# ScalarE issues the transfers of the own tokens' x and of the table of columns; SyncE keeps those of the weights

## Chip, cores and metric

The kernel runs on all 8 NeuronCores of one Trainium2 chip, with no exchange between them. The time is the device time of the slowest core, in microseconds (us). Each core has five engines with queues of their own (TensorE, VectorE, ScalarE, GpSimd, SyncE), and 16 DMA engines that serve the transfers which any of them issues. In the rows, PE is TensorE, PEld its weight loads, DVE VectorE, ACT ScalarE, POOL GpSimd and SP SyncE; a "q" behind a name is the engine's queue where it issues transfers.

## Reference

One encoder layer on 512 tokens of width 2048, in float32: RMSNorm, causal attention with 4 heads of 256 and a forget gate, residual, RMSNorm, SwiGLU with 5632 hidden columns, residual, and a last RMSNorm.

```python
h = _rmsnorm(x, norm_mix)
proj = h @ w_in                      # q, k, v, forget logits
cum = cumsum(log_sigmoid(f_logit))
p = softmax(where(s <= t, q.k / sqrt(256) + cum_t - cum_s, -inf))
x = x + (p @ v) @ w_out
h = _rmsnorm(x, norm_ffn)
x = x + (silu(g) * u) @ w_down       # g, u = h @ w_gate_up
return _rmsnorm(x, final_norm)
```

## The kernel before

Each core computes 64 of the 512 tokens from end to end and reads all weights itself: 165 tiles of 1 MB (128 partitions x 2048 float32) in the order of their use, 177 MB of traffic with the rest. The tiles go into `raw`, 20 slots of 1 MB. A list `LOADS`, worked out ahead, says in which sequence they come and which tile each one replaces; four of its entries are the turned x of all 512 tokens (`xT`), which stay longer. SyncE works through this list: before a load it waits until TensorE has used the tile that it replaces (`unit_used`), then until the load three places earlier has landed (`WINDOW` is 3), and issues. So at most three of these transfers are under way.

Two small inputs stand outside the list. `x_own` is the core's own 64 tokens, turned: 512 KB into `res` (128 partitions x 4 KB), counted by `own_in`. `cols` is a table of the gains, the gate's weights and its bias: 58 KB into `cols_sb` (128 partitions x 464 bytes), counted by `cols_in`. SyncE issues `cols` (L252) and `x_own` (L253) ahead of its loop (weights at L268, turned x at L266, the masks at L257).

Who waits for the two at the start:

- ScalarE squares `res` (L343, L344) once `own_in` is there. Its queue begins with the load of its function table, and then these squares.
- VectorE waits for `cols_in` and for constants of GpSimd, then forms `of_group` (L555) and the gate's weights times the gain, `gate_w` (L557, which raises `gate_v`).
- TensorE's first instruction waits for `gate_v`, then it sums the squares (L705, in `sum_squares`), waiting for ScalarE's squares quarter by quarter.
- GpSimd sets constants, waits for `cols_in` and `own_in`, and forms gain times x in four products (L307, in `gain`), which TensorE takes as the operand of the query products (L693, in `products`).

After the query products come the keys (L780 in `keys`), turned and multiplied into x to give scores (L817), the gate, softmax, the weighing of x by the probabilities (L912), the value products (L921, in `value`), the output projection, and the two halves of SwiGLU; the projections use `products` (L693) and `fold_rows` (L699).

Of the kernel before, what the change touches and what calls it, by code (L numbers as in the profile page):

```python
# [101 lines left out]
def fox_layer(nc, x_by_quarter, x_turned, x_own, cols, masks, weights, out):  # L102
    with ExitStack() as ctx:
        def sb(name, shape, dt=F32):
            return ctx.enter_context(nc.sbuf_tensor(name, shape, dt))

        def sem(name):
            return ctx.enter_context(nc.semaphore(name))
# [12 lines left out]
        res = sb("res", [P, ND, TOK])  # L121
# [19 lines left out]
        cols_sb = sb("cols_sb", [P, COLS])  # L141
# [17 lines left out]
        def flat(ap):  # L159
            return ap.rearrange("p a b -> p (a b)")  # L160
# [52 lines left out]
        cols_in, own_in, masks_in, out_done = sem("cols_in"), sem("own_in"), sem("masks_in"), sem("out_done")  # L213
# [29 lines left out]
        @block.sync  # L243
        def _(sp):
            def until_used(load):
                kind, n = load
                if kind == "w":
                    sp.wait_ge(unit_used, 2 * RANK[load] + 2)
                else:
                    sp.wait_ge(x_back, PER_CHUNK * (n + 1))  # L250

            sp.dma_start(cols_sb[:], cols).then_inc(cols_in, 16)  # L252
            sp.dma_start(flat(res[:, :, :]), x_own).then_inc(own_in, 16)  # L253
            for at, load in enumerate(LOADS):
                kind, n = load
                if load == ("w", PER_CHUNK):
                    sp.dma_start(masks_sb[:], masks).then_inc(masks_in, 16)  # L257
                if BEFORE[load] is not None:
                    until_used(BEFORE[load])

                if at >= WINDOW:
                    landed = LOADS[at - WINDOW]
                    sp.wait_ge(slot_in[SLOT[landed]], 16 * LANDINGS[landed])
                slot = SLOT[load]
                if kind == "xT":
                    sp.dma_start(raw[:, slot, :], x_turned[n]).then_inc(slot_in[slot], 16)  # L266
                elif n < TILES - 1:
                    sp.dma_start(raw[:, slot, :], weights[n]).then_inc(slot_in[slot], 16)  # L268
                else:
                    for part, landed in ((slice(0, UNIT), slot_in[slot]), (slice(UNIT, TILE), last_in)):  # L270
                        sp.dma_start(raw[:, slot, part], weights[n][:, part]).then_inc(landed, 16)
            for c in range(0, CHUNKS, 2):
                sp.wait_ge(scaled, c // 2 + 1)
                sp.dma_start(out[:, c * 256:(c + 1) * 256], wide[:, c * 256:(c + 1) * 256]).then_inc(out_done, 16)
            sp.wait_ge(out_done, 16 * CHUNKS)
# [60 lines left out]
        def _(act):  # L336
            def square(norm, c):
                if norm == 0:
                    act.wait_ge(own_in, 16)
                else:  # L340
                    act.wait_ge(added, CHUNKS * (norm - 1) + c + 1)
                if c == 0:
                    nc.scalar.activation(squares_ring[:, ND * TOK:], res[:, 0, :], ACT.Square).then_inc(squared, 1)  # L343
                nc.scalar.activation(quarter(squares, c), four_of(res, c), ACT.Square).then_inc(squared, 1)  # L344
# [48 lines left out]
            def take_ph(k):  # L393
                act.wait_ge(weighed, k + 1)

                if k >= 4:
                    act.wait_ge(unit_used, V0 + k - 3)
                nc.scalar.activation(ph[:, k % 4, :], ps[:, PH[k % 4], 0:H * TOK], ACT.Copy,  # L398
                                     scale=gain_mix[:, k:k + 1]).then_inc(ph_ready, 1)

            for c in range(CHUNKS):
                square(0, c)

# [276 lines left out]
        def _(pe):  # L680
# [91 lines left out]
            def keys(r):  # L772

                _, pair, c = JOBS[r]
                pe.wait_ge(q_ready, pair + 1)
                bank, u = job_bank(r), K0 + 2 * (2 * c + pair)
                landed(u)
                for e in range(2):
                    for b in range(2):
                        ins = nc.tensor.matmul(ps[half(b), bank, :], e_stat[:, 4 * pair + 2 * b + e, :],  # L780
                                               block_of(u + b, e, BANK), start=e == 0, stop=e == 1,
                                               skip_group_check=True)
                    ins.then_inc(unit_used, 1)

            def turn_k(r):
                _, pair, c = JOBS[r]
                pe.wait_ge(rows_taken, r + 1)

                if r >= 2:
                    kind, pair_before, _ = JOBS[r - 2]  # L790
                    if kind == "q":
                        pe.wait_ge(q_ready, pair_before + 1)
                    else:
                        pe.wait_ge(k_ready, r - 2 - pair_before)
                for n in range(PER_CHUNK):
                    ins = nc.tensor.transpose(ps[:, FOLD[r % 2], n * P:(n + 1) * P], rows[:, r % 2, n * P:(n + 1) * P],  # L796
                                              ident[:])
                ins.then_inc(rows_turned, 1)
# [287 lines left out]
```

## Time and profile before

| | |
|---|---|
| median of 3 runs | 544.73 us (541.97, 544.73, 565.02) |
| profiled execution | 546.27 us, its span on the slowest core 544.0 us |
| spans of the eight cores | 540.0 to 544.0 us |
| busy share on the slowest core | TensorE 81%, ScalarE 12%, VectorE 8%, GpSimd 2% |
| traffic | 177.99 MB, mean 327 GB/s over the span |
| chain that ended last | DMA 57%, TensorE 40%, ScalarE 1%, VectorE 1% |

The span runs from the first to the last instruction on a core; the time of the execution is that of the slowest core with what lies around the span. The chain is followed back from the last instruction to whatever released it.

### The profile page before, as it was taken

What the parts mean: (1) busy time and instruction counts of PE and PEld (TensorE: products, weight loads), DVE (VectorE), ACT (ScalarE), POOL (GpSimd) and SP (SyncE); (2) the same over time, 40 slices, a digit from 0 to 9 for tenths busy, and PEclk for the clock granted to TensorE, in tenths of its full rate; (3) what the DMA queues carried; (4) which work ended last, traced back from release to release, by engine and by line L of the source; (5) the groups of instructions that cost most, each with busy time, mean ns of one, the idle gap of its engine ahead of it and who ended that gap; (6) DMA issues with size and microseconds to landing.
All of it is one profiled execution on the core that took longest, in us unless ns stands there. A gap on an engine that the chain in (4) does not pass through costs nothing.

```text
span 544.0 us, 5081 instructions; the slowest of 8 cores (540.0 to 544.0 us)
## 1 busy us (share of the span) xinstructions
PE 442.2 (81%) x2104; PEld 190.0 (35%) x2104; DVE 44.8 (8%) x85; ACT 66.1 (12%) x127; POOL 13.2 (2%) x30
## 2 busy tenths in 40 slices
PE   5999999999999999999767667766766676666774
PEld 5223434777745444343222222222221121221222
DVE  0034312222010000000000000000000000000002
ACT  2033311311111201101000010000010000000001
POOL 4000000000001000000000000000000000000000
PEclk9999999999999999999999999999999999999999
DMA  8999999999999999999999999999999999999993
GB/s 235 338 339 329 338 343 346 326 341 337 311 314 332 335 342 334 341 331 329 335 351 340 336 334 334 343 339 327 328 334 331 343 342 332 339 334 337 339 335 117
DMA packets 25366, 177.99 MB, mean 327 GB/s; under 512 B 2944, under 2 KB 3456, under 8 KB 3968
## 3 DMA queue, kind: packets, MB, share of 16 engines
q1 hardware_dynamic: 25056, 177.41, 97.4%
q8 instruction: 17, 0.28, 0.2%
q10 hardware_dynamic: 288, 0.26, 0.1%
q14 instruction: 5, 0.04, 0.0%
HBM read 177.14 MB, written 0.52 MB: 327 GB/s over the span
## 4 chain that ended last, share of the span: by engine, by line
DMA 57%; PE 40%; ACT 1%; issue 1%; DVE 1%; DVEq 0%; SPq 0%
DMA raw<-weights 56%; PE ps L693 15%; PE ps L817 5%; PE ps L912 5%; PE ps L780 3%; PE ps L921 3%; PE ps L699 2%; PE ps L705 2%; PE ps L892 1%; DMA res<-x_own 1%; PE ps L796 1%; PE ps L808 1%; PE ps L725 1%; DVE xb L547 0%; ACT rows L371 0%
## 5 line engine op out<-in xcount | busy, mean ns | idle before, releaser
L693 PE MATMUL ps<-raw,h 128*64 128x512 f32 x768 | 181.9, 608 | 42.0 <-DMA raw<-weights 41.1
L693 PE MATMUL ps<-raw,aT 128*64 128x512 f32 x352 | 85.0, 603 | 42.9 <-DMA raw<-weights 42.5
L693 PEld LDWEIGHTS ps<-raw,h 128*64 128x64 f32 x768 | 51.0, 138 | 150.4 <-issue 81.3
L693 PEld LDWEIGHTS ps<-raw,aT 128*64 128x64 f32 x352 | 22.5, 136 | 99.3 <-DMA raw<-weights 50.8
L699 PEld LDWEIGHTS ps<-fold,rows 128*128 128x128 f32 x248 | 30.1, 191 | 25.7 <-issue 23.2
L467 ACT ACTIVATE rows<-ps,root 128x512 f32<-128x512 f32 x22 | 15.1, 687 | 177.2 <-PE ps L693 177.2
L699 PE MATMUL ps<-fold,rows 128*128 128x64 f32 x248 | 34.2, 281 | 0.8 <-ACT rows L368 0.8
L912 PE MATMUL ps<-h,xb 128*128 128x256 f32 x128 | 29.5, 384 | 0.8 <-DVE h L624 0.8
L817 PE MATMUL ps<-raw,qk 128*128 128x512 f32 x64 | 29.9, 605 | 0.0
L912 PEld LDWEIGHTS ps<-h,xb 128*128 128x128 f32 x128 | 23.7, 190 | 6.3 <-issue 3.3
L661 DVE TENSOR_TENSOR aT<-ps,wide 128x256 f32<-128x256 f32 x11 | 4.7, 425 | 221.2 <-PE ps L699 221.2
L780 PE MATMUL ps<-raw,e_stat 128*64 128x512 f32 x64 | 17.0, 656 | 0.9 <-ACT e_stat L375 0.9
L817 PEld LDWEIGHTS ps<-raw,qk 128*128 128x128 f32 x64 | 11.3, 189 | 17.0 <-issue 16.2
L705 PE MATMUL ps<-ones,squares_ring 128*128 128x1 f32 x64 | 11.1, 301 | 6.4 <-ACT squares_ring L344 6.4
L921 PE MATMUL ps<-raw,squares_ring 128*64 128x256 f32 x128 | 15.4, 385 | 0.0
L693 PE MATMUL ps<-raw,e_stat 128*64 128x512 f32 x64 | 14.6, 598 | 0.3 <-ACT e_stat L449 0.3
L705 PEld LDWEIGHTS ps<-ones,squares_ring 128*128 128x128 f32 x64 | 10.8, 261 | 8.0 <-issue 8.0
L492 ACT ACTIVATE rows<-ps 128x512 f32<-128x512 f32 x3 | 1.8, 597 | 91.5 <-PE ps L693 91.5
L551 DVE TENSOR_TENSOR res<-ps,res 128x256 f32<-128x256 f32 x7 | 3.0, 425 | 120.6 <-PE ps L699 120.6
L398 ACT ACTIVATE squares_ring<-ps,cols_sb 128x256 f32<-128x256 f32 x16 | 7.6, 474 | 38.8 <-PE ps L912 38.8
L547 DVE COPY xb<-ps 128x512 f32<-128x512 f32 x14 | 9.0, 686 | 33.6 <-PE ps L892 33.6
L357 ACT ACTIVATE squares_ring<-raw 128x512 f32<-128x512 f32 x16 | 9.7, 627 | 10.9 <-DVE seen L566 10.1
(98 smaller groups left out, 150.6 us busy)
## 6 DMA issues: line engine op xcount, KB each, us to landing
raw<-weights SPq DMA_DIRECT2D x163, 1024.0 KB, 9.3
raw<-x_turned SPq DMA_DIRECT2D x4, 1024.0 KB, 9.6
raw<-weights SPq DMA_DIRECT2D x2, 512.0 KB, 7.9
res<-x_own SPq DMA_DIRECT2D x1, 512.0 KB, 4.5
masks_sb<-masks SPq DMA_DIRECT2D x1, 384.0 KB, 10.1
out<-wide SPq DMA_DIRECT2D x2, 128.0 KB, 2.0
out<-wide ACTq DMA_DIRECT2D x2, 128.0 KB, 2.0
cols_sb<-cols SPq DMA_DIRECT2D x1, 58.0 KB, 2.1
```

The lines of the kernel that those rows point to most:

```text
L357: nc.scalar.activation(squared_x[:, k % 2, :], xT_of(k), ACT.Square).then_inc(xT_squared, 1)
L398: nc.scalar.activation(ph[:, k % 4, :], ps[:, PH[k % 4], 0:H * TOK], ACT.Copy, scale=gain_mix[:, k:k + 1]).then_inc(ph_ready, 1)
L467: nc.scalar.activation(rows[:, part, :], ps[:, 2 * (j % 2) + part, :], ACT.Copy, scale=root[:, 1:2]).then_inc(gu_taken, 1)
L547: nc.vector.tensor_copy(xb[:, k % TURNED, :], ps[:, X_BACK[k % 2], :]).then_inc(x_taken, 1)
L693: ins = nc.tensor.matmul(ps[half(b), bank, :], stat[:, first + b, :], block_of(u, b, BANK), start=start, stop=stop, skip_group_check=True)
L699: ins = nc.tensor.matmul(out(n), source[:, n * P:(n + 1) * P], fold[:], start=True, stop=True)
L705: ins = nc.tensor.matmul(ps[:, bank, 0:1], squares_ring[:, k * TOK:(k + 2) * TOK], ones[:, 0:1], start=k == 0, stop=k == ND - 1)
L725: ins = nc.tensor.matmul(ps[first:first + GROUP, GATE, :], gate_w[:, k, :], xT_of(k), start=t == 0, stop=t == HELD - 1, skip_group_check=True)
L780: ins = nc.tensor.matmul(ps[half(b), bank, :], e_stat[:, 4 * pair + 2 * b + e, :], block_of(u + b, e, BANK), start=e == 0, stop=e == 1, sk ...
L817: nc.tensor.matmul(ps[:, SCORE[pair], :], qk[:, k_job % 2, k % PER_CHUNK, :], xT_of(k), start=k == 0, stop=k == ND - 1).then_inc(scored, 1)
L912: ins = nc.tensor.matmul(ps[:, PH[k % 4], 0:H * TOK], xb[:, k % TURNED, j * P:(j + 1) * P], pT[:, j, :], start=j == 0, stop=j == NS - 1)
L921: ins = nc.tensor.matmul(ps[half(h % 2), O_ROWS[h // 2], 0:HD], ph[:, k % 4, h * TOK:(h + 1) * TOK], block_of(V0 + k, h, HD), start=k == 0 ...
```

## The change

The two transfers leave SyncE's queue and go to ScalarE's, at the head of it, with x_own ahead of the table. Nothing else differs: the same bytes, the same semaphores, the same waits.

```diff
@@ sync
-            sp.dma_start(cols_sb[:], cols).then_inc(cols_in, 16)
-            sp.dma_start(flat(res[:, :, :]), x_own).then_inc(own_in, 16)
             for at, load in enumerate(LOADS):
                 kind, n = load
                 if load == ("w", PER_CHUNK):
@@ scalar
+            nc.scalar.dma_start(flat(res[:, :, :]), x_own).then_inc(own_in, 16)
+            nc.scalar.dma_start(cols_sb[:], cols).then_inc(cols_in, 16)
             for c in range(CHUNKS):
                 square(0, c)
```

## Rows read from the trace of the kernel before

**Rows 1.** Cores: span from first to last instruction, mean granted TensorE clock.

```profile
core 2: 543.1 us, clock 0.994
core 3: 544.0 us, clock 0.994
```

**Rows 2.** Core 3 by stretch: us, TensorE busy (x), its clock, DMA share, GB/s.

```profile
2.00:3.00 1.00, 0.00 (x0) 1.00 0.87 170
3.00:6.00 3.00, 0.00 (x0) 1.00 0.99 250
...
20.00:130.00 110.00, 105.73 (x494) 0.98 1.00 338
...
140.00:160.00 20.00, 19.17 (x119) 1.00 0.95 299
```

**Rows 3.** Core 3, the chain that ended last: start, duration, what.

```profile
1.24 4.48 DMA res<-x_own
6.45 6.95 PE ps L705 x32
13.40 9.90 PE ps L693 x32
...
25.64 3.45 PE ps L780 x8
...
35.04 1.87 PE ps L780 x8
...
223.49 9.00 DMA raw<-weights
```

**Rows 4.** SyncE's waits, 130 to 160 us, core 3, then core 0: total, times, longest.

```profile
SPq L268 <- PE ps L921: 6.5, 3, 3.4
...
SPq L268 <- PE ps L921: 0.9, 2, 0.6
```

**Rows 5.** Cores 0, 7, 3: last value products; then 140 to 160 us, cores 0, 7.

```profile
144.88 3.67 PE L921 MATMUL ps<-raw,squares_ring 128*64 128x256 f32 x32
...
146.06 3.67 PE L921 MATMUL ps<-raw,squares_ring 128*64 128x256 f32 x32
...
146.82 3.67 PE L921 MATMUL ps<-raw,squares_ring 128*64 128x256 f32 x32
...
140.00:160.00 20.00, 19.17 (x114) 1.00 1.00 340
...
140.00:160.00 20.00, 19.17 (x118) 1.00 1.00 330
```

**Rows 6.** Core 3, instructions from the start: start, us, engine line, [idle before, its releaser].

```profile
0.81 0.38 SPq L252 DMA_DIRECT2D cols_sb<-cols  x1
0.81 1.28 ACT L343 ACT_TABLE_LOAD   x1 [0.81 <-PEq L1070]
...
1.24 0.42 SPq L253 DMA_DIRECT2D res<-x_own  x1
...
1.71 11.76 SPq L268 DMA_DIRECT2D raw<-weights  x5
...
3.73 0.18 DVE L555 TENSOR_REDUCE of_group<-ident 128x4 f32<-128x16 f32 x1 [3.73 <-POOL fold L291]
3.82 0.75 DVE L557 TENSOR_TENSOR xb<-cols_sb 128x64 f32<-128x64 f32 x1
...
5.74 0.26 ACT L343 ACTIVATE squares_ring<-res 128x64 f32<-128x64 f32 x1 [3.65 <-DMA res<-x_own]
5.87 2.32 POOL L307 TENSOR_TENSOR h<-res,cols_sb 128x256 f32<-128x256 f32 x4 [1.33 <-DMA res<-x_own]
```

**Rows 7.** Core 3, transfers issued (the third of the weights, the table): KB each, us to landing.

```profile
raw<-weights SPq DMA_DIRECT2D x1, 1024.0 KB, 14.3
...
cols_sb<-cols SPq DMA_DIRECT2D x1, 58.0 KB, 2.1
```

**Rows 8.** Core 7, the core whose TensorE starts last: its first instructions.

```profile
7.81 6.96 PE L705 MATMUL ps<-ones,squares_ring 128*128 128x1 f32 x32 [7.81 <-ACT squares_ring L344]
```

## Prediction

> **What bounds the kernel now.** I read the cores first, then the memory traffic by stretch, then the chain of work that ended last, then what the SyncE queue waits for. The program is long on every core, and the metric is the slowest one: core 3 with 544.0 us, core 2 next with 543.1 [rows 1]. Traffic runs at 338 GB/s with the DMA engines' share at 1.00 over the long middle [rows 2]: the stream of weights is the resource that is used up. The chain says when it is also the last to arrive. From 223.49 us on, the chain is one weight transfer after another; before that it is TensorE, starting from the landing of x_own (issued at 1.24, 4.48 us long), 6.95 us of sums of squares, 9.90 us of query products, and so on [rows 3]. So TensorE is behind the stream for the first 220 us, catches it, and waits on it to the end.
>
> These two parts meet at one place. Between 130 and 160 us SyncE waits 6.5 us in three waits on core 3 for the value products (L921), because a slot may only be refilled when TensorE has read it; on core 0 it is 0.9 us [rows 4]. While it waits, the stream thins: in 140 to 160 us core 3 moved 299 GB/s [rows 2], core 0 340 [rows 5]. What is lost there is lost to the end, for nothing after 223 us catches up with the stream. How late TensorE must be can be read across the cores. The last block of value products starts at 144.88 us on core 0 (no loss), at 146.06 on core 7 (330 GB/s) and at 146.82 on core 3 [rows 5]. Against 340 GB/s over 20 us the losses are 0.6 and 2.4 us, for starts later by 1.18 and 1.94 us: 3.0 us lost for 3.1 us of lateness, so about one for one, with scatter, and beginning at about 144.9. **A later start of TensorE costs about what it is late; an earlier one gains nothing beyond that edge.** That core 3 is the latest has a cause of its own: its first key job took 3.45 us where the same eight products later took 1.87 [rows 3], so 1.6 us belong to a slow clock in that one stretch.
>
> **The change part by part.**
>
> *SyncE loses two issues.* Its queue starts the table of columns at 0.81 and x_own at 1.24, then the first weights at 1.71 [rows 6]. Without the two, the first three weight transfers are issued 1.71 - 0.81 = 0.90 us earlier. That is the upper bound of the gain, not its size: the same bytes have to be moved by the same engines, and in 3 to 6 us their share is already 0.99 [rows 2]. Below that, 0. Also, whatever the stream gains it loses again at the waits of rows 4 on a core where they bind. I take -0.3 us.
>
> The Trainium skill bears on this ("DMA: Bandwidth & Descriptors", section "Issuing engines are not separate DMA queues"): transfers issued from several engines run on the same 16 DMA engines and interleave, and only issue time on the sequencer is saved. By it the gain has the same ceiling of 0.90 us, and the price of interleaving, which follows, would be the larger term. The trace of before agrees as far as the share of 0.99 goes; no row of it has two queues loading at once.
>
> *ScalarE gains two issues.* They cost 0.42 and 0.38 us on SyncE [rows 6]; on ScalarE I take the same. ScalarE has nothing to do there: it loads its table from 0.81 for 1.28 us and then waits 3.65 us for x_own [rows 6]. With the issues first, the table is loaded from about 1.7 to 3.0, still ahead of x_own. Cost 0 under that cover. If the table load stayed ahead of the issues, x_own would go out at 2.09 instead of 1.24, 0.85 us later; I count that as a rival. What is queued behind on ScalarE is the first square (L343), which waits for x_own anyway.
>
> *x_own shares the engines.* This is the term that decides. Now it stands alone behind the small table, ahead of all weights; after, it stands beside a queue with 3 MB of weights. The trace shows no such sharing, so I bound it. x_own is 0.52 MB, the rate at the start is 250 GB/s [rows 2]. Data begin to move just before 2 us; I count from 1.85. Now table and x_own, 0.58 MB, are through at about 4.6 us (170 GB/s in 2 to 3 us, then 250 [rows 2]), and x_own counts as landed at 5.72: 1.1 us of tail. If x_own goes first: 1.85 + 2.1 + 1.1 = 5.1 us. With equal shares of bytes, 1.05 MB pass until it is through: 1.85 + 4.2 + 1.1 = 7.2. If each of its 4 KB rows alternates with an 8 KB row of weights, or if a whole weight transfer goes ahead, 1.57 MB pass: 1.85 + 6.3 + 1.1 = 9.3. The extreme is the third weight transfer's own landing, 14.3 us after its issue [rows 7]. I take the middle, 7.2, as nothing says which queue is preferred.
>
> *The table of columns goes from first to last.* Now it lands 2.1 us after its issue [rows 7], at 2.9, and VectorE waits for a constant of GpSimd instead (until 3.73); gate_w is ready at 4.57, and TensorE, whose first instruction waits for it, starts at 6.45 [rows 3, 6]. The cover is thus 6.45 - 4.57 + 0.83 = 2.7 us: from a landing later than 5.6 the table, and no more x_own, sets TensorE's start. In the new sequence it lands behind x_own, by 0.5 us at least and by 4.2 (one weight transfer at 250 GB/s) at most; I take 0.8, as on its own its packets took under 1 us. So 8.0, and with VectorE's two instructions (3.73 to 4.57 is 0.84) TensorE starts at 8.9. Before, the eight cores start between 6.45 and 7.81 us [rows 3, 8], in the middle 7.1. **TensorE starts 1.8 us later**, bounds 6.5 (-0.6) and 14.4 (+7.3), and 17.9 for the extreme.
>
> GpSimd waits for both transfers and then takes 2.32 us for its four products [rows 6]; TensorE wants the first of them 6.95 us after its start, so this stays hidden. The three weight transfers and the masks behind them see 0.58 MB less ahead of them and the same beside them: nothing.
>
> *What is late next.* TensorE has no slack until 147 us: the chain holds no transfer between 6.45 and 223.49 us [rows 3], so whatever it starts later it stays later. So the 1.8 us arrive at the value products, less or more by the clock. Core 3's 9.90 us of query products [rows 3] are slow in their first part, and when the clock rises is not tied to the kernel's start, so this moves single cores by 1 to 2 us either way and the mean by nothing. A typical core goes from 144.9 to 146.7 and loses 1.8 us. Of the slowest: core 2 goes from 543.1 to 544.9; core 3 from 544.0 to 545.8 if its slow stretch returns, to 544.2 if not. So the slowest is between 544.9 and 545.8, in the middle 545.3.
>
> **Sum.** Against the profiled execution (546.27 us, span 544.0, 2.27 us around it): +1.3 - 0.3 = +1.0, 547.3. That execution stands 1.54 us above the median of the runs, 544.73, which is core 3's slow stretch within what it can explain. Against the median: 544.73 + 1.0 = 545.7, rounded to 545.8 for the scatter that a maximum of eight takes upward.
>
> **Rivals.**
> 1. *x_own goes first, and the table right behind it.* Each of the two queues is short at that moment and ScalarE issues first. x_own at 5.1, table at 5.6, TensorE at 6.5: 0.6 us earlier than now, nothing lost at the value products on most cores, and up to 0.9 us of the stream gained. 543.3 to 544.3 us, say 543.8. For it: the two issues go out at 0.81 from both engines. Against: the share is 0.99 right from 3 us, so the engines have no room to take both at full rate.
> 2. *Slower: the table waits behind a weight transfer of its own, after x_own did.* Place: TensorE's first wait, for gate_w; price: 9.3 + 4.2 = 13.5, so TensorE starts at 14.4, +7.3 us at the start and, one for one from 144.9 on, up to 7.3 us at the value products. It decides from a landing at 5.6 on. With whole or half of that, 548.5 to 552, say 550.5. The extreme, both behind all three weight transfers, starts TensorE at 17.9: 544.73 + 10.8 = 555.5, at the edge of 2%.
> 3. *It doesn't do what it says:* the table load of ScalarE runs ahead of its issues. x_own goes out 0.85 us later than now, and all of the above moves by 1.28 us: 547.0.
>
> The skill has a rule that leads to the second rival ("DMA: Bandwidth & Descriptors", section "Queues, rings and completion order"): a DMA engine takes turns between queues packet by packet, and a packet is a group of descriptors. By it a small transfer would wait for one group of weights before each of its own turns. No row here shows the turns.
>
> **How the numbers follow.** Forecast 545.8 us, its own range 544 to 548: 0.55. First rival (543.8): 0.20. Second (550.5): 0.18, its extreme beside it 0.03. Third (547.0): 0.04. A range of 542.0 to 551.0 leaves out the extreme, the top of the second rival and the bottom of the first. Differences under 2% (below 533.8 or above 555.6 are the bounds) are about what a measurement of this kernel can't tell from no change; only the extreme reaches it: faster 0.01, same 0.95, slower 0.04.
>
> **What would show it.** In the profile of the changed kernel: the first weights issued at about 0.8 us on SyncE; x_own and the table on ScalarE's queue ahead of its table load; x_own landing about 6.4 us after its issue; VectorE's gate_w product ended by the table and no more by GpSimd's constant; TensorE's first sums at 8 to 10 us; SyncE's waits for L921 longer on most cores than 0.9 us, and less than 335 GB/s in 140 to 160 us on more than three cores. The prediction is wrong if TensorE starts no later than 7.1 us (the sharing costs nothing), or if it starts late and the stream in 140 to 160 us is still at 338 (the edge isn't where I put it). The stream's rate over the middle differing by 1% between runs would move the time by more than all of this, 5 us.

## The result, and the profile after

The changed kernel took 573.52 us (median of 6 runs, 570.56 to 574.81), the kernel before 554.88 (6 runs: 541.97, 543.2, 544.73, 565.02, 565.09, 567.0). The ratio is 1.054, 95% interval [1.0509, 1.0571]: slower, and outside the range that was given. The profiled execution took 570.56 us.

In part of the executions of most kernels here, the kernel before among them, a pair of cores is held at a granted clock of 0.81 for a long stretch (some 160 us where a trace shows it), and the ratio sets runs of the change in which this happened to at least one pair (all six did) against the three runs of before in which it didn't. So two things have to be told apart, what the change does and what the clock does.

The cores show it at once (changed kernel; span, mean granted clock):

```profile
core 0: 543.9 us, clock 0.988
...
core 3: 568.8 us, clock 0.937
...
core 7: 545.0 us, clock 0.995
```

Cores 2 to 5 stand at 565.6 to 568.8 us with a clock of 0.936 to 0.945, the other four at 543.9 to 546.1. Against 540.0 to 544.0 before [rows 1], undisturbed cores lost about 4 us in this execution, the others some 26.

**What the change does** is seen at the start. The changed kernel, core 3, instructions in order of time (columns as in rows 6):

```profile
0.81 13.08 SPq L266 DMA_DIRECT2D raw<-weights  x5
0.81 0.42 ACTq L400 DMA_DIRECT2D res<-x_own  x1
...
1.25 0.45 ACTq L401 DMA_DIRECT2D cols_sb<-cols  x1
...
1.74 1.28 ACT L341 ACT_TABLE_LOAD   x1 [1.74 <-PEq L1071]
...
9.93 0.26 ACT L341 ACTIVATE squares_ring<-res 128x64 f32<-128x64 f32 x1 [6.91 <-DMA res<-x_own]
...
13.75 0.18 DVE L556 TENSOR_REDUCE of_group<-ident 128x4 f32<-128x16 f32 x1 [13.75 <-DMA cols_sb<-cols]
13.80 2.32 POOL L305 TENSOR_TENSOR h<-res,cols_sb 128x256 f32<-128x256 f32 x4 [9.26 <-DMA cols_sb<-cols]
```

The weights go out 0.9 us earlier, x_own 0.43 us earlier, and the table load follows the two issues, all as forecast. But ScalarE gets x_own at 9.93 us and not at 5.74, and VectorE's first instruction is released by the table at 13.75 us, no more by GpSimd's constant at 3.73 [rows 6]. The chain of core 3 (start, duration, what) begins with the table:

```profile
0.81 0.42 ACTq L400
...
1.25 12.47 DMA cols_sb<-cols
...
14.54 6.99 PE ps L706 x32
```

TensorE starts at 14.54 us instead of 6.45 [rows 3]; over the eight cores at 13.4 to 14.9 instead of 6.45 to 7.81 [rows 3, 8]. That is 7 us. Why the transfers take so long stands in the count of packets by queue (a packet of a load is one row; q1 is SyncE's, q10 ScalarE's; packets, MB, share of the engines), for 2 to 3 us, when the transfers begin, for 4 to 5 us and then for 11 to 12 us of core 3:

```profile
q1 hardware_dynamic: 16, 0.13, 71.4%
q10 hardware_dynamic: 8, 0.03, 29.6%
```

```profile
q1 hardware_dynamic: 30, 0.25, 57.9%
q10 hardware_dynamic: 29, 0.12, 39.0%
```

```profile
q1 hardware_dynamic: 41, 0.30, 83.0%
q10 hardware_dynamic: 39, 0.02, 5.8%
```

**One packet from each queue in turn**: first 4 KB rows of x_own against 8 KB rows of weights, then 464-byte rows of the table against 8 KB rows (by their 0.30 MB, 37 of the 41 are such rows). The first microsecond shows how large a turn is: after 16 rows of weights, as many as there are DMA engines, 8 rows of x_own have already had theirs. At one for one, x_own's 128 rows let 128 rows of weights pass, 1 MB, and the table's 128 rows another 1 MB, although the table is only 58 KB. Its landing takes 12.5 us instead of 2.1 [rows 7].

At the value products the late start arrives. Core 7 of the changed kernel, whose clock stays at 1.00: the last block of L922 (L921 before), SyncE's waits from 100 to 160 us, and two stretches of the stream (columns as in rows 5, 4 and 2):

```profile
151.32 3.67 PE L922 MATMUL ps<-raw,squares_ring 128*64 128x256 f32 x32
```

```profile
SPq L266 <- PE ps L922: 28.5, 7, 6.0
```

In the kernel before, the same core and stretch:

```profile
SPq L268 <- PE ps L921: 2.8, 2, 1.9
```

The two stretches after the change:

```profile
130.00:140.00 10.00, 10.00 (x65) 1.00 0.70 247
140.00:160.00 20.00, 19.17 (x124) 1.00 0.80 259
```

The block starts 5.3 us later than before on this core [rows 5], after a first instruction 5.6 us later (13.41 us against 7.81 [rows 8]). SyncE waits 28.5 us for the value products, and against 340 GB/s the stream loses 2.7 and 4.8 us; the core ends 4.0 us later than before (545.0 against 541.0).

**What the clock does** is seen on core 3 of the same execution (the same three views, SyncE's waits from 100 to 220 us):

```profile
174.67 4.43 PE L922 MATMUL ps<-raw,squares_ring 128*64 128x256 f32 x32
```

```profile
SPq L266 <- PE ps L922: 56.2, 8, 13.1
```

```profile
100.00:130.00 30.00, 29.04 (x111) 0.81 0.71 248
130.00:140.00 10.00, 10.00 (x57) 0.81 0.30 107
140.00:160.00 20.00, 20.00 (x102) 0.81 0.62 203
160.00:220.00 60.00, 59.21 (x305) 0.87 0.89 297
```

The block of 32 products takes 4.43 us instead of 3.67 and starts 23.4 us later than on core 7, of which 1.1 us are the start of the core. In the end the core is 23.8 us behind core 7. Where the clock falls and rises again (core 3):

```profile
36.00:40.00 4.00, 4.00 (x16) 1.00 1.01 342
40.00:44.00 4.00, 4.00 (x20) 0.85 1.01 327
```

```profile
195.00:200.00 5.00, 5.00 (x24) 0.81 0.99 339
200.00:205.00 5.00, 5.00 (x33) 0.96 1.03 354
```

So the clock is down from about 41 to 201 us, which lies in the part of the kernel in which TensorE is the late one (to 223 us in the kernel before [rows 3]).

### The profile page after: what moved, and what is told of

Read it like the earlier page. It is cut to its first block, busy times and chain, and to the rows that moved or that the text cites. A ratio compares the mean times of both kernels' runs of the same rounds, so it can differ in the third digit from the quotient of the medians.

```text
span 568.8 us, 5081 instructions; the slowest of 8 cores (543.9 to 568.8 us)
## 1 busy us (share of the span) xinstructions
PE 468.2 (82%) x2104; PEld 202.6 (36%) x2104; DVE 44.6 (8%) x85; ACT 66.0 (12%) x127; POOL 13.2 (2%) x30
## 4 chain that ended last, share of the span: by engine, by line
DMA 53%; PE 45%; ACT 1%; DVE 1%; issue 0%; DVEq 0%; SPq 0%; ACTq 0%
DMA raw<-weights 50%; PE ps L694 17%; PE ps L913 6%; PE ps L818 6%; PE ps L922 3%; PE ps L781 3%; PE ps L700 2%; DMA cols_sb<-cols 2%; PE ps L706 2%; PE ps L893 1%; PE ps L809 1%; PE ps L797 1%; PE ps L726 1%; DVE xb L548 0%; ACT rows L369 0%
## 5 line engine op out<-in xcount | busy, mean ns | idle before, releaser
L694 PE MATMUL ps<-raw,aT 128*64 128x512 f32 x352 | 86.3, 614 | 41.3 <-DMA raw<-weights 41.3
L913 PE MATMUL ps<-h,xb 128*128 128x256 f32 x128 | 35.6, 442 | 0.8 <-DVE h L625 0.8
L818 PE MATMUL ps<-raw,qk 128*128 128x512 f32 x64 | 35.5, 700 | 0.0
L913 PEld LDWEIGHTS ps<-h,xb 128*128 128x128 f32 x128 | 27.8, 222 | 8.4 <-issue 3.9
L706 PE MATMUL ps<-ones,squares_ring 128*128 128x1 f32 x64 | 11.4, 306 | 14.5 <-DVE xb L558 14.5
L818 PEld LDWEIGHTS ps<-raw,qk 128*128 128x128 f32 x64 | 13.0, 217 | 20.7 <-issue 19.9
L781 PE MATMUL ps<-raw,e_stat 128*64 128x512 f32 x64 | 18.2, 696 | 0.9 <-ACT e_stat L373 0.9
L922 PE MATMUL ps<-raw,squares_ring 128*64 128x256 f32 x128 | 18.4, 442 | 0.0
L694 PE MATMUL ps<-raw,e_stat 128*64 128x512 f32 x64 | 17.3, 692 | 0.2 <-ACT e_stat L450 0.2
L706 PEld LDWEIGHTS ps<-ones,squares_ring 128*128 128x128 f32 x64 | 11.1, 268 | 16.2 <-DVE xb L558 14.5
L922 PEld LDWEIGHTS ps<-raw,squares_ring 128*64 128x64 f32 x128 | 9.8, 155 | 6.5 <-issue 1.6
## 6 DMA issues: line engine op xcount, KB each, us to landing
cols_sb<-cols ACTq DMA_DIRECT2D x1, 58.0 KB, 12.5
```

Source lines behind the costliest of these rows:

```text
L694: ins = nc.tensor.matmul(ps[half(b), bank, :], stat[:, first + b, :], block_of(u, b, BANK), start=start, stop=stop, skip_group_check=True)
L706: ins = nc.tensor.matmul(ps[:, bank, 0:1], squares_ring[:, k * TOK:(k + 2) * TOK], ones[:, 0:1], start=k == 0, stop=k == ND - 1)
L818: nc.tensor.matmul(ps[:, SCORE[pair], :], qk[:, k_job % 2, k % PER_CHUNK, :], xT_of(k), start=k == 0, stop=k == ND - 1).then_inc(scored, 1)
L913: ins = nc.tensor.matmul(ps[:, PH[k % 4], 0:H * TOK], xb[:, k % TURNED, j * P:(j + 1) * P], pT[:, j, :], start=j == 0, stop=j == NS - 1)
L922: ins = nc.tensor.matmul(ps[half(h % 2), O_ROWS[h // 2], 0:HD], ph[:, k % 4, h * TOK:(h + 1) * TOK], block_of(V0 + k, h, HD), start=k == 0 ...
```

## The experiments

Theories: **A**, the late start does all of it, the drop of the clock too; **B**, the late start costs its few us, and the drop is a toss that depends on the chip; **C**, the second queue's traffic does it by itself. For the sharing: **D**, a packet from each queue in turn; **E**, equal shares of bytes. The runs fell on four chips (P: e1 to e4, Q: e5 to e8, R: e9 to e12, S: e13 to e15), each beside the kernel before. Medians called "without a drop" leave out the runs in which two cores of a pair (0 and 1, 2 and 3, 4 and 5, 6 and 7) stood over 12 us behind the others.

**e1: the changed kernel again, on chip P.** No edit.

> The changed kernel once more, beside the kernel before on the same chip. Theory A (the late start of TensorE, 14 instead of 7 us, is what lets the granted clock drop to 0.81 on some cores): again every run near 570 to 575 us with at least two cores at a mean clock near 0.94, and the other cores at 543 to 547. Theory B (the drop is a toss that has nothing to do with the change, and six runs fell on one side): in some of the runs no core drops, and those take 545 to 548 us.

551.42 us against 545.65, ratio 1.0129 [1.0105, 1.0153], with no pair of cores behind the others in any of 4 runs and every mean clock at 0.979 or above. This is the change without the clock: 5.8 us, and theory A in its strict form has fallen.

**e2: the queues of before, TensorE started late.**

```diff
@@ tensor, first instruction
+            pe.wait_ge(slot_in[SLOT[LOADS[1]]], 16)
             pe.wait_ge(gate_v, 1)
```

> The kernel before, with one more wait: TensorE starts only when the second tile of weights has landed, at about 13 us instead of 7. Queues and transfers are those of before. Theory A (late start alone): as the changed kernel, 568 to 575 us where the clock drops on some cores, and 544 to 547 us on cores where it does not. Theory C (the second queue's traffic does it, not the start): 543 to 547 us with no drop. Theory B (a toss): half of the runs near 565 to 572, half near 545.

550.67 us, ratio 1.0111 [1.0078, 1.0144], again without a drop. The first products, core 0, and the same two stretches and waits as above:

```profile
13.04 3.15 PE L705 MATMUL ps<-ones,squares_ring 128*128 128x1 f32 x14 [13.04 <-DMA raw<-weights]
```

```profile
SPq L268 <- PE ps L922: 29.4, 6, 6.0
```

```profile
130.00:140.00 10.00, 10.00 (x62) 1.00 0.64 211
140.00:160.00 20.00, 19.17 (x128) 1.00 0.82 269
```

The picture of the change, with one queue only. Theory C is out: **the late start alone gives the loss**, 5.0 us for a start of 12.7 to 13.9.

**e3: the change, with the weights held back until both have landed.**

```diff
@@ sync
+            sp.wait_ge(own_in, 16)
+            sp.wait_ge(cols_in, 16)
             for at, load in enumerate(LOADS):
```

> The change, but SyncE issues its first weights only when x_own and the table have landed, so nothing shares the engines with them. Theory A: x_own lands at about 4.5 us, TensorE starts at 5 to 6, no core drops where none does in the kernel before; the weights start 4 us later, of which up to 3 us are lost to the end: 543 to 548 us. Theory C: as the changed kernel, near 570.

545.59 us, ratio 1.0001 [0.9978, 1.0024]. Without sharing, the two land at 4.8 and 4.9 us (core 0):

```profile
4.92 0.18 DVE L558 TENSOR_REDUCE of_group<-ident 128x4 f32<-128x16 f32 x1 [4.92 <-DMA cols_sb<-cols]
4.98 1.34 SPq L268 DMA_DIRECT2D raw<-weights  x3
...
5.72 2.51 PE L708 MATMUL ps<-ones,squares_ring 128*128 128x1 f32 x11 [5.72 <-DVE xb L560]
```

The weights are issued 3.3 us later than before [rows 6], TensorE starts about 1.5 us earlier (mean of the cores), and the sum of both is no measurable change. ScalarE's queue by itself costs nothing that shows; what it shares the engines with does.

**e4: only x_own on ScalarE, the table stays first on SyncE.**

```diff
@@ sync
             sp.dma_start(cols_sb[:], cols).then_inc(cols_in, 16)
-            sp.dma_start(flat(res[:, :, :]), x_own).then_inc(own_in, 16)
@@ scalar
+            nc.scalar.dma_start(flat(res[:, :, :]), x_own).then_inc(own_in, 16)
```

> Only x_own goes to ScalarE; the table stays first on SyncE. x_own shares with the weights and lands at 9 to 10 us, the table at 3. Theory A: TensorE starts at 10 to 10.7 us, half-way; undisturbed cores 542.5 to 545.5 us, and the drop comes at some rate between before and after. The share of the table's place in the delay is then 4 us of 7.

544.48 us, ratio 0.9993 [0.9974, 1.0013]. The expectation missed: TensorE starts at 5.3 to 7.4 us and not at 10. The packets from 3 to 4 us of core 7, and its start:

```profile
q10 hardware_dynamic: 72, 0.29, 74.8%
q1 hardware_dynamic: 90, 0.04, 17.2%
```

```profile
7.44 6.96 PE L705 MATMUL ps<-ones,squares_ring 128*128 128x1 f32 x32 [7.44 <-ACT squares_ring L343]
```

What x_own has beside it in its first microseconds is the table, in 464-byte rows: with a packet from each in turn, x_own gets 0.29 of 0.33 MB. By the time the first row of weights comes (4.3 us on core 7), some 100 of its 128 rows have been started. The rule that ruins the change is here on x_own's side.

**e5: the changed kernel, on chip Q.** No edit.

> The changed kernel a third time, for how often the granted clock drops. Theory A (the late start makes the drop more frequent): more of its runs with a core at a mean clock below 0.975 than of the kernel before, and then 565 to 575 us. Theory B (a toss and a matter of the chip): no more often than before; where no core drops, 550 to 552.5 us.

Ratio 1.0154 [1.0115, 1.0192]; without a drop 553.2 us against 546.0, 7.1 us more; with a drop 573.2 (2 of 6 runs) against 568.1 (4 of 12), 5.1 us more. The late start costs about the same in both, as far as two runs tell.

**e6: the two of ScalarE swapped.**

```diff
@@ scalar
-            nc.scalar.dma_start(flat(res[:, :, :]), x_own).then_inc(own_in, 16)
             nc.scalar.dma_start(cols_sb[:], cols).then_inc(cols_in, 16)
+            nc.scalar.dma_start(flat(res[:, :, :]), x_own).then_inc(own_in, 16)
```

> The change with the two transfers of ScalarE swapped: the table first, x_own second. Theory D (the DMA engines take one packet, a row, from each queue in turn): the table's 128 short rows each wait for an 8 KB row of weights and land no sooner than 7 us, then x_own's 128 rows alternate in the same way and land at 13 to 14; TensorE starts at 14 to 15 us and the time is that of the change, 550 to 552.5 us. Theory E (the queues share by bytes): the table lands at 3 to 4, x_own at 7 to 8, TensorE starts at 8 to 9 us, 545.5 to 547.5 us.

Ratio 1.0106 [1.0075, 1.0136], 551.8 us without a drop. Core 7:

```profile
8.65 0.18 DVE L556 TENSOR_REDUCE of_group<-ident 128x4 f32<-128x16 f32 x1 [8.65 <-DMA cols_sb<-cols]
...
13.94 0.26 ACT L341 ACTIVATE squares_ring<-res 128x64 f32<-128x64 f32 x1 [10.93 <-DMA res<-x_own]
```

58 KB take until 8.65 us although they go first: theory D, not E. Which of the two is first doesn't matter, as both are 128 packets.

**e7: the first three weight transfers in halves, with 4 KB rows.**

```diff
@@ sync
+                if at < SPLIT:
+                    for part in (slice(0, UNIT), slice(UNIT, TILE)):
+                        sp.dma_start(raw[:, slot, part], weights[n][:, part]).then_inc(slot_in[slot], 16)
```

(`SPLIT` is 3, and those slots' counts are raised by the additional 16.)

> The change with the first three weight transfers cut into halves, so that their rows are 4 KB instead of 8 KB; bytes and sequence stay. Theory D: x_own waits for half as many bytes and lands at about 7.2 us, the table behind it at 9 to 10; TensorE starts at 10 to 11 us, 547 to 549.5 us. Theory E: nothing changes, x_own at 9, the table at 13, 550 to 552.5 us.

Ratio 1.0077 [1.0044, 1.0111], 550.1 us without a drop (2 of 5 runs), 4.1 more than before. From 4 to 5 us of core 7, and its start:

```profile
q10 hardware_dynamic: 27, 0.11, 76.7%
q1 hardware_dynamic: 26, 0.11, 36.0%
```

```profile
11.39 6.99 PE L715 MATMUL ps<-ones,squares_ring 128*128 128x1 f32 x32 [11.39 <-DVE xb L567]
```

Still one for one, now with equal bytes. TensorE starts at 11.1 to 12.3 us, 2.5 earlier than in the change, and the table lands 2.5 us sooner (10.4 to 11.5 against 12.4 to 13.9 in e5). x_own gained less than expected (8.7 to 9.9 us, not 7.2), and why stays open: the 217 GB/s of this microsecond are no less than the change moved in some of its own (core 3: 213 in 3 to 4 us, 217 in 5 to 6). D holds, the size of its gain was too high.

**e8: TensorE waits for the third tile.**

```diff
+            pe.wait_ge(slot_in[SLOT[LOADS[2]]], 16)
             pe.wait_ge(gate_v, 1)
```

> The kernel before, with TensorE waiting for the third tile of weights: it starts at about 17 us, 10 later than before and 3.5 later than with the wait for the second tile. Theory F (from the value products' edge on every us of lateness costs one): 553.5 to 555.5 us. If the loss saturates instead, because the stream runs ahead in the slots: 551 to 552.

Ratio 1.0183 [1.0148, 1.0218]: without a drop 555.8 us against 546.0, 9.8 more for a start at 16.2 to 17.1, 9.5 later. One for one, no saturation. 4 of its 6 runs had a drop; in the profiled one cores 4 and 5 were held, here core 4:

```profile
30.00:34.00 4.00, 3.21 (x20) 0.95 0.94 322
34.00:38.00 4.00, 2.83 (x12) 0.81 1.03 356
...
190.00:195.00 5.00, 5.00 (x26) 0.90 1.00 279
```

It begins just before 34 us here and ends in 190 to 195, again some 160 us.

**e9: e2 again, on chip R.** No further edit.

> The kernel before with TensorE waiting for the second tile of weights, again, for the frequency of the clock's drop with the queues of before. Theory A (a late start makes the drop more frequent): more than half of its runs have a pair of cores near 0.94 and take 570 to 575 us, while fewer of the kernel before do. Theory B (a toss and a matter of the chip): as often as in the kernel before. Without a drop 549.5 to 552 us.

558.5 us against 551.64 without a drop, ratio 1.0114 [1.008, 1.0148], no pair held back beyond the others in 6 runs; the late start costs 6.9 us here. On this chip nearly all cores have a mean clock between 0.92 and 0.97 in every run with the real weights. The trace shows what such a mean is made of. Core 0:

```profile
30.00:45.00 15.00, 13.04 (x54) 0.81 1.01 337
45.00:51.00 6.00, 6.00 (x26) 1.00 1.00 346
```

Core 1 reads the same 0.81 and 1.00 there. It is the level of the long drop, but taken and left again nine times on these two cores, for 15 us each, up to 326 us of the kernel. The traces of e13 to e15 have it in pieces of 2 to 10 us on cores of one die. So the drop of some 160 us is one form of it, which only the traces of the change and of e8 show.

**e10: all on SyncE, x_own ahead of the table.**

```diff
@@ sync
-            sp.dma_start(cols_sb[:], cols).then_inc(cols_in, 16)
             sp.dma_start(flat(res[:, :, :]), x_own).then_inc(own_in, 16)
+            sp.dma_start(cols_sb[:], cols).then_inc(cols_in, 16)
```

> All on SyncE as before, but x_own ahead of the table. Both share with nothing: x_own at about 4 us, the table at 4.6 to 5, TensorE starts at 5.5 to 6, 1.2 us earlier than before, and the weights are issued as before. By one for one beyond the edge at the value products, cores that were late gain up to 1.2 us: 543.5 to 545.5 us, the same within what can be told.

550.64 us against 551.66 on the same chip, ratio 0.9975 [0.9951, 0.9998]. TensorE starts at 5.35 to 6.47 us, 1.1 earlier than before, as on core 0:

```profile
5.35 6.99 PE L705 MATMUL ps<-ones,squares_ring 128*128 128x1 f32 x32 [5.35 <-DVE xb L557]
```

This is the one version whose interval lies below the kernel before, by 1 us, at the limit of what can be told; in e15, which repeats it, the gain isn't clear of the noise.

**e11 and e12: all weights zero, in the changed kernel and in the kernel before.**

```diff
@@ launch
+    weights = np.zeros_like(weights)
```

The transfers, the instructions and x stay; every product with a weight is zero.

> The changed kernel with zeros for all weights (so every product with them is zero; x, norms, table and all transfers stay). Theory G (the drop follows the electrical load of the products): no core drops in any run, 550 to 553 us. If the drop has nothing to do with the data: as often as with the real weights.

> The kernel before with zeros for all weights, as the partner of the changed kernel with zeros. Theory G: no drop, 543.5 to 546.5 us, so that the two differ by the late start alone, 6 to 7.5 us.

551.40 us (10 runs) against 546.27 (4 runs), no drop in any of the 14. (The real weights had one in 2 of 41 runs on this chip, so the count says little; the clock says more.) Mean clocks of two cores each, e11 and then e12:

```profile
core 0: 548.6 us, clock 0.995
core 1: 547.5 us, clock 0.986
```

```profile
core 0: 540.7 us, clock 0.987
core 1: 539.5 us, clock 0.991
```

On this chip the kernel before with the real weights took 551.66 us at a clock near 0.94, and with zeros 546.27 at 0.98 or above on every core of every run. The clock follows the data, and **with the clock out of the way the change costs 5.1 us**.

**e13 to e15: counting drops on chip S.** The change, e2's edit, and e10's edit.

> Theory A (a late start makes the drop more frequent): a pair near 0.94 in clearly more of its runs than of the kernel before on the same chip. Theory B (a toss and a matter of the chip): the same share. Without a drop 550 to 553.5 us.

> Theory A: as the change, more drops than in the kernel before. Theory B: the same share. Without a drop 549.5 to 552 us.

> The early start. Theory A: drops at most as often as in the kernel before. Theory B: the same share as in the others. Without a drop 543.5 to 545.5 us, at most 1.5 us below the kernel before.

Ratios: 1.0125 [1.0086, 1.0163] for the change, 1.015 [1.0108, 1.0192] for the late start, 0.9983 [0.996, 1.0006] for the early one. Runs with a drop, late starts (the change, e2, e6 to e8 and their repeats) against early ones (before, e3, e4, e10, e15):

```
chip        late starts    early starts
recorded    6 of 6         3 of 6
P           0 of 8         2 of 39
Q           11 of 22       4 of 12
R           0 of 6         2 of 35
S           2 of 13        3 of 29
```

The three recorded runs of before in the first row are counted by their times, 565.02 to 567.0 us, as their cores are not on record; two runs of before on chip P, 554.69 and 555.12 us with a pair 11 us behind, fall short of the 12 us and are not counted. In three of the five rows the late ones stand higher, by amounts that such small counts don't settle; in two they have none at all. The row decides more than the kernel. (Which chip the recorded runs had isn't known.) **Whether a late start makes the drop more frequent stays open**; that it is enough for one, or needed for one, is refuted.

## Why the prediction was wrong

*Right.* What bounds the kernel, the place of the loss and its price: SyncE's waits for the value products, one for one from the edge on. Without a drop, TensorE's start (mean of the eight cores of a profile, against 7.1 in the kernel before) and the time:

```
                         start later by    time longer by
x_own first (e10, e15)   -1.1              -1.0, -0.7
x_own alone (e4)         -0.7              -1.3
half rows (e7)           +4.6              +4.1
the wait (e2, e9, e14)   +6.2              +5.0, +6.9, +8.0
zeros (e11 against e12)  +6.7              +5.1
the change (e1, e5, e13) +7.1              +5.8, +7.1, +5.8
table first (e6)         +7.2              +5.8
third tile (e8)          +9.5              +9.8
```

The scatter is that of the three waits, 5.0 to 8.0 us for the same start. e3 isn't in the table, as it holds back the weights too.

The issues on ScalarE cost nothing, the table load follows them (the third rival is out), and the weights go out 0.90 us earlier without anything to show for it. The second rival came closest: it gave 14.4 us for TensorE's start where 14.5 was measured on core 3, and a loss of up to 7.3 us. Its picture, the table behind one whole weight transfer, is not what happens; the rows alternate. That both let the same 1 MB pass is luck: the table has 128 rows, and so has a weight transfer.

*Wrong, the first step that failed: "I take the middle, 7.2, as nothing says which queue is preferred", and for the table "I take 0.8".* Neither equal bytes nor precedence holds but one packet each. x_own was ready for ScalarE at 9.9 us, where the bound for alternating rows had given 9.3; the table came 3.8 us later, where the bound of a whole weight transfer had given 4.2. Both ends had been worked out and stood as a bound and a rival at 0.18; the forecast took the middle of the first and the lower part of the second. The table was priced by its bytes ("on its own its packets took under 1 us"), while in turns with long rows it is priced by its count of rows. With 14.4 instead of 8.9 the same sum gives 544.73 + 7.3 - 0.3 = 551.7, and the runs without a drop measured 551.4, 553.2 and 552.2.

The Trainium skill ("DMA: Bandwidth & Descriptors", section "Queues, rings and completion order") has the engines take turns between queues by packets of several descriptors. The trace agrees that it is turns, not bytes; it differs in their size, as the first microsecond has one row per engine before the other queue's turn, and the measurement decides.

*Wrong, the second, and the larger part of the miss: the granted clock was in the sum only as the 1.6 us of core 3's first key job.* One of the three runs of before that were shown took 565.02 us, 20 us above the next, and the prediction says nothing of it. By its size it is the drop, though its cores are not on record: with a pair held back, the kernel before took 567.8 to 568.5 us on chip Q. In the changed kernel 160 us at 0.81, in the stretch where TensorE is late, put core 3 24 us behind core 7. The recorded gap of 573.5 against 543.3 (the mean of the three undisturbed runs of before) is 30 us; 5 to 7 of them are the late start, as the change measures it in e1, e5, e11 and e13, and what is left, 23 to 25, is put down to the clock, which fits the 23.8 us between cores 3 and 7. What sets off the drop, and why all six recorded runs of the change had it, stays open. Had the recorded run fallen on chip P, it would have been 1.3% and not 5.4%, and 551.4 would have missed the end of the given range by 0.4.

## What to carry to other kernels

A short transfer that the first instruction waits for should not be issued on a second queue beside a stream of long rows: it then pays one long row for each row of its own, however few bytes it has. Ahead of the stream on the same queue the two cost at most 0.9 us of issue, and TensorE started 7 us sooner. Before a ratio of some per cent is put down to a change, look at the clock and the span of each core: a pair of cores held back was worth about four times the change itself.

## What the runs showed of the hardware that was not expected

- Two queues take turns packet by packet whatever the packet's length: 30 to 29 with 8 KB against 4 KB, 41 to 39 with 8 KB against 464 bytes, 26 to 27 with 4 KB against 4 KB.
- The clock's level of 0.81 comes to pairs of cores (0 and 1, 2 and 3, 4 and 5, or 6 and 7). In the traces of the change and of e8 it begins at 33 to 42 us, lasts about 160 us and ends while TensorE is as busy as before; in the traces of e9, e10 and e13 to e15, on two other chips, it comes in seven to twelve shorter pieces per core that has it, and in those of e2 and e4 in one piece of 15 and of 3 us on one pair. With all weights zero neither of the two traces has it. The Trainium skill ("TensorE: Matmul & The Clock Gate", section "Seeing it yourself") tells of a limiter at 13/16 of the clock for a whole die that depends on the data; the level and the data agree with the runs, the pairs don't.
- A low mean clock need not cost anything: in five of the six recorded runs of the change a pair stood at a mean of 0.94 or below with spans of 542.8 to 548.8 us, near those of undisturbed cores (in one, cores 2 and 3 at 0.94 with 545.1 and 546.7 us). No trace has such a pair, so where the clock fell there is a guess. What such a stretch costs can be seen in e9, core 4: from 251 to 305 us, behind the place where the stream becomes the limit, the clock is at 0.82 and the stream still moves 339 GB/s at a DMA share of 1.00.
